# The second expert gather of a PEER layer regrouped as 16 tokens by 8 experts, summed on the column quarters of TensorE

## The edit

For v alone, slot j of a group now brings the 8 experts of 16 tokens: slot j = 4a + q (a = 0, 1; q = 0 to 3) holds tokens 32q + 16a to 32q + 16a + 15, each with its 8 experts, so that a partition is a pair of token and expert. The weights then stand down the partitions, and the stationary matrix of a slot is 128x32: the weights, each in the column of its token. Four slots of one a (`QUAD`) write to the four quarters of 32 partitions of `y`, one matmul each for a half of 512 columns. For the sample group the old assignment stays, with 32 columns, all in the first quarter.

The indices and the weights of a group have to be turned for it. DVE spreads both with a mask (`turn`, one 128x256 instruction into `apart`), PE multiplies them with two constant matrices (256 and 8 columns, into a PSUM bank of its own, `turned`), and ACT copies the result to `vidx` (indices) and `spread` (stationary matrices). The 8 diagonals fall away. The steps stand 3, 2 and 1 quarters ahead of the group's first v gather. Since the turning takes indices and weights together, the v gathers of a group can only be issued when its weights are known, which is new: `V_LAG` is 10 instead of 5. `V_EARLY` is 1.5 instead of 0.75. One PSUM bank goes from the dense products to `turned` (`NACC` 5). v rows are set free by fours.

```diff
-NACC = 6
+NACC = 5
...
-V_EARLY, V_LAG = 0.75, 5
-DOTS_LAG, DIAG_LAG, SUMS_LAG = 2, 1, 2
+QUAD = 4
+V_EARLY, V_LAG = 1.5, 10
+DOTS_LAG, TURN_LEAD, SUMS_LAG = 2, 3, 2
...
-            def expert_sums(s):
+            def turn(g):
+
+                pe.wait_ge(s_apart, g + 1)
+                if g == 0:
+                    pe.wait_ge(s_mask, 1)
+                else:
+                    pe.wait_ge(s_spread, g)
+                pe.matmul(turned[:, 0:SLOT * 32], apart[g % 2][:, P:2 * P], to_rows, start=True, stop=True)
+                pe.matmul(turned[:, 256:256 + SLOT], apart[g % 2][:, 0:P], to_gather, start=True, stop=True).then_inc(s_turned, 1)
+
+            def expert_sums(g, a):
...
-                pe.wait_ge(s_diag, s + 1)
+                pe.wait_ge(s_spread, g + 1)
...
-                pe.wait_ge(s_vt[j], 16 * (g + 1))
+                for j in range(QUAD * a, QUAD * a + QUAD):
+                    pe.wait_ge(s_vt[j], 16 * (g + 1))
                 for h in range(2):
-                    mm = pe.matmul(y[:, h, :], diag[:, s % NDIAG, :], vt_row[j][:, h * 512:(h + 1) * 512],
-                                   start=first, stop=True, skip_group_check=True)
+                    for q in range(QUAD):
+                        j = QUAD * a + q
+                        rows = slice(32 * q, 32 * q + 32) if g < GROUPS else slice(0, 32)
+                        mm = pe.matmul(y[rows, h, :], spread[g % NTURN][:, 32 * j:32 * j + 32], vt_row[j][:, h * 512:(h + 1) * 512],
+                                       start=first and (g < GROUPS or q == 0), stop=True, skip_group_check=True)
                 mm.then_inc(s_vrd, 1)
...
-            def diagonal(s):
+            def turn(g):
...
+                if g >= NTURN:
+                    act.wait_ge(s_vidxread, g - NTURN + 1)
+                act.wait_ge(s_turned, g + 1)
+                act.copy(vidx[g % NTURN], turned[:, 256:256 + SLOT]).then_inc(s_vidx, 1)
+                act.copy(spread[g % NTURN], turned[:, 0:SLOT * 32]).then_inc(s_spread, 1)
...
+            def turn(g):
+
+                dve.wait_ge(s_wcol, g + 1)
+                if g >= 2:
+                    dve.wait_ge(s_turned, g - 1)
+                dve.tensor_tensor(apart[g % 2].rearrange("p (t s k) -> p t s k", t=2, s=16),
+                                  known[:, g % NWEIGHTS, :, :].unsqueeze(2).to_broadcast([P, 2, 16, SLOT]),
+                                  sixteenth.unsqueeze(1).unsqueeze(3).to_broadcast([P, 2, 16, SLOT]), ALU.mult).then_inc(s_apart, 1)
...
-                    pool.wait_ge(s_vrd, SLOT * (g - 1) + j + 1)
+                    pool.wait_ge(s_vrd, 2 * (g - 1) + j // QUAD + 1)
+                if g < GROUPS:
+                    pool.wait_ge(s_vidx, g + 1)
```

More of the change, by code:

```diff
@@ L274 @@
            for t in range(TILES + 1)]
-NWEIGHTS, NINDEX, NDIAG = 24, 15, 16
-assert all(s // SLOT + NWEIGHTS > (k - WEIGHTS_LAG) // PARTS + 1 for k, slots in enumerate(V_AT) for s in slots)
-assert all(s // (2 * SLOT) + NINDEX > k // 8 + 1 for k, slots in enumerate(V_AT) for s in slots)
+V_FROM = [next(k for k, slots in enumerate(V_AT) if SLOT * g in slots) for g in range(GROUPS + 1)]
+NWEIGHTS, NINDEX, NTURN = 26, 3, 3
+assert all(g + NWEIGHTS > (V_FROM[g] + 4) // PARTS + 2 for g in range(GROUPS))
+assert all(V_FROM[g] - TURN_LEAD > PARTS * g + WEIGHTS_LAG for g in range(GROUPS))
 A_H = 0
@@ L289 @@
 A_Y = A_HCUR + 2 * D
-A_DIAG = A_Y + 4 * D
-A_STAGE = A_DIAG + 2 * D
+A_SPREAD = A_Y + 4 * D
+A_TURN = A_SPREAD + NTURN * SLOT * 32
+A_STAGE = A_TURN + 768 + 64
 A_CAND = A_STAGE + 4 * NKEYS
@@ L390, in peer_program @@
         ysum, xin, gt2p, gfin = [area(A_Y + i * D, D) for i in range(4)]
-        diag = area(A_DIAG, NDIAG * P, NDIAG)
+        spread = [area(A_SPREAD + i * SLOT * 32, SLOT * 32) for i in range(NTURN)]
+        apart = [area(A_TURN + i * 2 * P, 2 * P) for i in range(2)]
+        to_rows = area(A_TURN + 512, SLOT * 32)
+        column, sixteenth, to_gather = area(A_TURN + 768, 32), area(A_TURN + 800, 16), area(A_TURN + 816, SLOT)
         stage = [area(A_STAGE + a * 2 * NKEYS, 2 * NKEYS) for a in range(2)]
@@ L404, in peer_program @@
         w_s = pk[:, 32:40]
-        wcol = [pk[:, 296 + SLOT * i:296 + SLOT * (i + 1)] for i in range(NWEIGHTS)]
+        known = pk[:, 296:296 + 2 * SLOT * NWEIGHTS].rearrange("p (g t k) -> p g t k", g=NWEIGHTS, t=2)
+        wcol = [known[:, i, 1, :] for i in range(NWEIGHTS)]
         keyi, posi, pos2 = pku[:, 0:32], pku[:, 32:48], pku[:, 48:80]
@@ L408, in peer_program @@
         eidx = [pku[:, 88 + TOPK * a:88 + TOPK * (a + 1)] for a in range(NINDEX)]
+        vidx = [pku[:, 88 + TOPK * NINDEX + SLOT * a:88 + TOPK * NINDEX + SLOT * (a + 1)] for a in range(NTURN)]
         s_c, s_par, s_x, s_const, s_conv0 = sem("s_c"), sem("s_par"), sem("s_x"), sem("s_const"), sem("s_conv0")
@@ L1307, in _ @@
                     weights(g)
-                if DIAG_LAG <= k < len(V_AT) + DIAG_LAG:
-                    for s in V_AT[k - DIAG_LAG]:
-                        diagonal(s)
+                if k + TURN_LEAD - 2 in V_FROM:
+                    turn(V_FROM.index(k + TURN_LEAD - 2))
                 if k % 8 == 5 and k // 8 + 1 <= HEADS:
@@ L1647, in chunk @@
                     gains(3 * DC, prm("g2"))
+                    sieves()
                 for c in range(DC):
@@ L1803, in _ @@
                         shares(head)
+                if k + TURN_LEAD in V_FROM[0:GROUPS]:
+                    turn(V_FROM.index(k + TURN_LEAD))
                 if k - 1 in TILE_AT[0:TILES]:
@@ L1841, in gather_u @@
                     pool.wait_ge(s_urd, SLOT * (g - 1) + j + 1)
-                gather(u_row[j], X["u_tab"], indices(g, j), s_u[j], {})
+                head_over = g < GROUPS and g % 2 and j == SLOT - 1
+                gather(u_row[j], X["u_tab"], indices(g, j), s_u[j], {"engine_sem": s_idxread} if head_over else {})
             def gather_v(g, j):
@@ L1847, in gather_v @@
                 else:
-                    pool.wait_ge(s_vrd, SLOT * (g - 1) + j + 1)
-                head_over = g < GROUPS and g % 2 and j == SLOT - 1
-                gather(vt_row[j], X["v_tab"], indices(g, j), s_vt[j], {"engine_sem": s_idxread} if head_over else {})
+                    pool.wait_ge(s_vrd, 2 * (g - 1) + j // QUAD + 1)
+                if g < GROUPS:
+                    pool.wait_ge(s_vidx, g + 1)
+                idx = vidx[g % NTURN][:, j:j + 1] if g < GROUPS else eidx_s[:, j:j + 1]
+                gather(vt_row[j], X["v_tab"], idx, s_vt[j], {"engine_sem": s_vidxread} if g < GROUPS and j == SLOT - 1 else {})
             def clear_keys(ch):
```

53 lines of the change are left out of this document (37 added, 16 removed).

## The computation

```python
def peer(h, w_pq, sub_keys, u_tab, v_tab):
    q = (hf @ w_pq).reshape(n, PEER_HEADS, 2, PEER_DHALF)
    s = jnp.einsum('nhsd,hskd->nhsk', q, sub_keys)
    sv, si = lax.top_k(s, PEER_TOPK)
    cand = sv[:, :, 0, :, None] + sv[:, :, 1, None, :]
    ...
    fv, fp = lax.top_k(cand, PEER_TOPK)
    eidx = jnp.take_along_axis(cidx, fp, axis=-1)        # n x 128 experts
    g = jax.nn.softmax(fv, axis=-1)
    ...
    u = jnp.take(u_tab, ec, axis=0)
    act = jax.nn.gelu(jnp.einsum('cd,ced->ce', hc, u), approximate=False)
    wgt = gc * act
    vr = jnp.take(v_tab, ec, axis=0)
    return jnp.einsum('ce,ced->cd', wgt, vr)
...
    x2 = x1 + gt2 * peer(h2, ...)                        # then the final norm
```

## Where the time went without the edit

| | us |
|---|---|
| median of 3 runs | 2138.61 |
| lowest and highest run | 2133.48, 2144.41 |
| the profiled execution's own time | 2134.49 |
| its span, first to last instruction | 2132.7 |

### Its profile

The page is one execution under the profiler, slowest core; times in us unless marked ns, Lnnn a source line. Parts: engine busy times, 40 slices in busy tenths (PEclk is TensorE's granted clock), DMA queues, the critical chain, the costliest instruction groups (busy, mean ns, idle before and its releaser), DMA issues. The chain is left out here.

```text
span 2132.7 us, 22914 instructions
## 1 busy us (share of the span) xinstructions
PE 1835.9 (86%) x6802; PEld 1112.6 (52%) x6802; DVE 1213.9 (57%) x3052; ACT 639.4 (30%) x1850; POOL 1126.1 (53%) x1046
## 2 busy tenths in 40 slices
PE   6989999788976879899887998888888888888888
PEld 5877888666654556677665643333333333233333
DVE  3365101487888887668775555555555555555531
ACT  2446101233553443112233232222232222322122
POOL 0000000154644455556566677777777777777773
PEclk9999999989998899899999999999999999999999
DMA  9754345699988679899999999999999999999996
GB/s 350 270 190 152 128 148 169 212 383 362 353 293 303 234 278 340 330 355 377 377 354 370 388 383 409 402 391 396 378 409 398 387 388 374 396 405 377 381 393 238
DMA packets 203594, 704.95 MB, mean 331 GB/s; under 512 B 22696, under 2 KB 32240, under 8 KB 203184
## 3 DMA queue, kind: packets, MB, share of 16 engines
q0 software_dynamic: 149760, 545.33, 67.0%
q1 hardware_dynamic: 53712, 158.16, 21.0%
HBM read 692.84 MB, written 12.64 MB: 331 GB/s over the span
## 5 line engine op out<-in xcount | busy, mean ns | idle before, releaser
L1002 PE MATMUL y<-arena 128*128 128x512 f32 x2080 | 980.5, 609 | 165.5 <-DMA arena<-in_v_tab,pku 123.2
L1825 POOL DMA_INDIRECT arena<-in_u_tab,pku x520 | 570.6, 1097 | 727.2 <-DVE pku L1752 330.2
L1700 DVE CUSTOM_DVE_ANT_0 arena<-arena 128x1024 f32<-128x1024 f32 x520 | 625.0, 1224 | 445.6 <-DMA arena<-in_u_tab,pku 437.7
L1002 PEld LDWEIGHTS y<-arena 128*128 128x128 f32 x2080 | 379.0, 192 | 706.5 <-issue 600.8
L726 PE MATMUL acc<-arena 128*128 128x256 f32 (+1 forms) x2816 | 639.3, 384 | 14.2 <-DVE arena L1383 7.6
L1825 POOL DMA_INDIRECT arena<-in_v_tab,pku x520 | 552.6, 1063 | 179.0 <-issue 126.0
L726 PEld LDWEIGHTS acc<-arena 128*128 128x128 f32 x2816 | 536.5, 191 | 130.3 <-issue 42.5
L1279 ACT ACTIVATE arena<-const,pk 128x128 f32<-128x128 f32 x520 | 164.9, 387 | 0.0
L1267 ACT ACT_TABLE_LOAD x37 | 47.5, 1283 | 237.7 <-issue 197.6
L1270 ACT ACTIVATE pk<-pk 128x1 f32<-128x1 f32 x520 | 103.5, 281 | 2.1
L1267 ACT ACTIVATE pk<-pk 128x8 f32<-128x8 f32 x65 | 13.5, 208 | 299.8 <-issue 279.2
(11 more groups left out here) (197 smaller groups left out, 1180.7 us busy)
## 6 DMA issues: line engine op xcount, KB each, us to landing
arena<-w_mod SPq DMA_DIRECT2D x48, 512.0 KB, 5.6
arena<-w_pq SPq DMA_DIRECT2D x32, 512.0 KB, 6.6
arena<-w_xr SPq DMA_DIRECT2D x20, 512.0 KB, 9.0
arena<-w_qk SPq DMA_DIRECT2D x20, 512.0 KB, 7.3
arena<-w_gr SPq DMA_DIRECT2D x20, 512.0 KB, 5.5
arena<-w_rnn SPq DMA_DIRECT2D x16, 640.0 KB, 4.0
arena<-in_u_tab,pku POOLq DMA_INDIRECT x520, 7.1
arena<-in_v_tab,pku POOLq DMA_INDIRECT x520, 6.6
```

Of the source, the lines that this page charges most:

```text
L1002: mm = pe.matmul(y[:, h, :], diag[:, s % NDIAG, :], vt_row[j][:, h * 512:(h + 1) * 512], start=first, stop=True, skip_group_check=True)
L1700: dve.tensor_tensor_reduce(u_row[j], u_row[j], hcur[tile % 2], 1.0, 0.0, ALU.mult, ALU.add, dots[g % 2][:, j:j + 1]).then_inc(s_urd, 1)
L1825: pool.indirect_dma_start(out=row, out_offset=None, in_=table, in_offset=bass.IndirectOffsetOnAxis(ap=idx, axis=0), **more).then_inc(signa ...
```

## Expected

DMA and POOL's issuing were taken to bound the stage after 1200 us, with 72 us of DMA time idle beside the dense part; terms summed to -29 us, giving 2110 us (2092 to 2127), 8 in 10 from 2072 to 2165.

## Timing with the edit

Run time went down by 1.9%.

| | before | after |
|---|---|---|
| median of the runs on one chip, us | 2136.57 (10 runs) | 2098.04 (9 runs) |
| lowest and highest, us | 2127.37, 2144.41 | 2083.72, 2104.85 |
| the profiled execution's own time, its span, us | 2134.49, 2132.7 | 2109.87, 2108.1 |

The ratio is 0.981, with a 95% interval of 0.978 to 0.984: 1.9% faster, 38.5 us, where -29 us (a ratio of 0.986) was forecast. The profiled execution of after was 12 us above the median of its runs, so its trace shows 25 of the 38.5 us.

What follows compares the result with a forecast made beforehand.

Steps and rivals of the forecast that it cites:

- v gathers leave the last stage: After the dense part: 85 fewer v gathers at 1.30 us each, -110 us, bounds -105 to -116.
- the new waits of that stage: Last stage: POOL sometimes held at v gathers until `vidx` is ready, +5 us, bounds 0 to +40.
- dense part: +67, PE -4, `turn` +2, tile 0 +3: Beside dense work: 85 added gathers +67 us, cheaper PE sums -4, DVE's turning +2, tile 0 finishing earlier +3.
- one bank less: Dense products: losing one PSUM bank costs 0, bounds 0 to +5, since no shown wait named a bank.
- the end, sample group: Very end: waits for buffers freed by fours +5 us; the sample group's sums at lower clock +3 us.
- So that stage goes at the pace of the gathers, DMA and POOL's issuing together: After 1200 us: transfers and POOL's issuing set the pace, 1.37 us a gather; PE, 82% busy, is not late.
- 0.75 x 1.73 = 1.30 us before, 1.5 x 0.43 = 0.65 now: PE's sums per quarter beside the dense part, before and after; relief priced at -4 us, bounds -19 to 0.
- two thirds of the idle time absorbed: 600 to 800 us: two thirds of 33 us idle DMA time filled by moved gathers; 43 us absorbed in all.
- the first rival: All absorbable idle time filled, PE's 19 us count, no new wait: -71 us, about 2068 us; chance 0.10.
- The slower rival: POOL held at each group's first v gather, 1 us lost for each of 64 groups: 2169 us; chance 0.18.
- the signs named: If right: dense part ends 50 to 80 us later, PE about 25% busy after 1200 us, DMA share 0.9 from 600 to 900.
- one sign of being wrong: Another time for one 512 KB gather, which the changed order of rows could bring.

Runs made afterwards that it cites:

- e1_before_five_banks: Kernel before with five PSUM banks instead of six for the dense products (NACC 5): 2147.46 us, ratio 1.0049.
- the shift alone: Kernel before with V_EARLY 1.5 and V_LAG 10 instead of 0.75 and 5, old diagonals and sums kept: 2097.06 us, ratio 0.979.
- the shift with a lag of 5: Kernel before with V_EARLY 1.5, V_LAG kept at 5, and without POOL's counting instruction ahead of each gather: 2083.63 us, ratio 0.974.
- e5_half_v_rows: Kernel after with v gathers of 2 KB rows instead of 4 KB, sums using that half twice: 2090.93 us in one execution.
- e9_rows_in_psum: Kernel before with V_EARLY 1.5, V_LAG 5, and hidden rows copied to PSUM for DVE's dot products after the dense part: 2061.25 us, ratio 0.962.

## Looking back

### Why the prediction was right, and where it was not

The direction, the range and the mechanism held: idle transfer time beside the dense part was filled by gathers taken out of the last stage. That the sum came as close as it did is luck: its largest errors cancel, +30 and -31 us. Against the trace's -24.6 us:

| term | forecast | measured | from |
|---|---|---|---|
| v gathers leave the last stage | -110 (85 x 1.30) | -79.6 (77 x 1.03) | quarters 140 to 250 |
| the new waits of that stage | +5 | in the line above, some 9 | POOL's idle time, 0.019 x 484 |
| dense part: +67, PE -4, `turn` +2, tile 0 +3 | +68 | +36.8 | quarters 0 to 140 |
| one bank less | 0 (0 to +5) | +9.5 (7 to 10 alone) | first u gather; `e1_before_five_banks` |
| the end, sample group | +8 | +8.7 | quarter 250 to the end |
| sum | -29 | -24.6 | |

**The pace of the last stage was misread.** The step that failed is "So that stage goes at the pace of the gathers, DMA and POOL's issuing together", and the price of 1.30 us built on it. Half the bytes of v did not raise the pace, so the transfers had no part in it. The 1.30 was the middle between POOL's bare 1.24 us and the 1.37 of before, as if the gathers that stay kept their pace; but a dot product lengthens the gather beside it, and the 484 that stayed took 1.42 us each instead of 1.36. The mean gather from 1400 to 1900 us went from 1.059 to 1.100 us, and to (211.4 + 179.9) / 361 = 1.084 in the shift alone, which has no regrouping:

```profile
L1825 POOL DMA_INDIRECT arena<-in_v_tab,pku x197 | 211.4, 1073 | 60.0 <-issue 45.1 <-PE y L1002 14.9
L1825 POOL DMA_INDIRECT arena<-in_u_tab,pku x164 | 179.9, 1097 | 50.0 <-issue 36.3 <-PE y L1002 13.7
```

Why it rose stays open. The share of u gathers, each with a dot product, rose from 39 to 45% (144 of 367, 160 of 352), which would fit. But the shift with a lag of 5 has the same 45% and the mean of before, (216.1 + 173.0) / 369 = 1.054 us:

```profile
L1825 POOL DMA_INDIRECT arena<-in_v_tab,pku x203 | 216.1, 1065 | 61.9 <-issue 36.0 <-PE y L1002 25.9
L1825 POOL DMA_INDIRECT arena<-in_u_tab,pku x166 | 173.0, 1042 | 50.6 <-issue 50.6
```

Nor does a gather that leaves the stage have one price. Between quarters 140 and 250 it took 1.03 us with it from before to after, 1.19 to the shift alone (91.4 us, 77 gathers), 1.33 to the shift with a lag of 5 (98.1 us, 74 gathers), and 1.81 from 1.5 to 1.75 in the kernel after (41.7 us, 23 gathers), each by one execution of a kernel. So -110 was too much for the pair that was forecast, and its lower bound of 1.24 us a gather no bound; but 1.03 is no rule either.

**PE's relief was reckoned against the wrong load.** The step "0.75 x 1.73 = 1.30 us before, 1.5 x 0.43 = 0.65 now" is right in its two costs, but it sets the relief against the load of before. With the shift, the old form would have cost 1.5 x 1.73 = 2.6 us in every quarter, and PE is then full from 900 to 1100 us, as the shift alone shows. Measured so, the relief is 25.5 us, where -4 (bounds -19 to 0) stood. The +67 beside it is about what the shift alone costs (895.6 - 833.3 = 62.3 us): two thirds of the idle time absorbed was true of a kernel whose PE is not relieved. With PE's share taken away, more was absorbed, as the first rival ("more of it") had it: its dense part, 56 - 19 + 2 = +39, is near the +36.8 measured, its last stage is not. A part that only pays together with another has to be priced in the state that the other leaves.

**The bank.** "No wait shown names a bank" overlooked one: PE's wait of 2.4 us for ACT, ahead of a dense product at 407 us, was in the trace of before and is a wait for a bank, on the path to the first gather.

**What held.** Four products run at a time: sums between dense products, in PE's timeline of after:

```profile
909.47 5.51 PE L739 MATMUL acc<-arena 128*128 128x264 f32 x15
914.91 1.92 PE L1028 MATMUL y<-arena 128*32 128x512 f32 x16
916.76 3.60 PE L739 MATMUL acc<-arena 128*128 128x264 f32 x15
```

From 914.91 to 916.76 it is 1.85 us for four gathers, 0.46 each, near the forecast's 0.43, and the dense product behind starts where they end, so changing the form costs no gap, as the earlier trace rows had it. The rule that the Trainium skill has on this (TensorEngine Tiling (Array Packing), Key Properties), a drain at each change of the mode, shows in none of these rows. Four products of 0.433 us one behind the other would be 1.73 us, so the two changes of form together cost at most 0.12. The 0.46 us a gather hold only where the granted clock is near the full one (see below). The end, three rows of its timeline:

```profile
2054.66 3.64 PE L1028 MATMUL y<-arena 128*32 128x512 f32 x16 [3.99 <-DMA arena<-in_v_tab,pku]
...
2059.16 0.94 POOL L1890 DMA_INDIRECT arena<-in_v_tab,pku  x1 [2.97 <-PE y L1028]
...
2083.20 16.13 PE L1028 MATMUL y<-arena 128*32 128x512 f32 x32 [3.46 <-DMA arena<-in_v_tab,pku]
```

POOL waits 2.97 us for a four, where 1 to 3 us were forecast, seven such waits sum to 17.4 us (15 forecast), and the sample group's sums are 16.13 us long against 13.97 in the earlier trace rows (+2.2, +3 forecast). The slower rival, POOL held for `vidx`, did not come: from 1300 to 1900 us its waits for ACT are

```profile
POOL arena L1890 <- ACT pku L1318: 1.5, 5, 0.3
```

and the chain that makes the indices ends in time. Of the signs named, the dense part's end came 46 us later (quarter 140 at 1289.6 instead of 1243.3), a little under the 50 to 80; PE was 38% busy instead of 25%, at a lower clock. The DMA share reached 0.94 and 0.96 but only 0.84 from 700 to 800 us. And one sign of being wrong came in part: a gather took POOL another time than before, 1.100 us in the mean.

### What to carry to other kernels

Ask of a stage full of gathers whether the issuing engine or the transfers set its pace: add up the issuer's busy time and its gaps, and if they fill the stretch, a DMA share of 1.00 doesn't make the transfers the bound, though their own limit can lie close behind, here 4%. Move work by a number in the schedule, alone, before a new data layout is built for it: here that gave the whole gain, and the layout paid only once PE had become the bound. A long DVE instruction with both inputs in SBUF lengthens the gathers that GpSimd issues beside it; one input in a free PSUM bank took that away, 22 us for two copies.

### What the runs showed of the hardware

- One indirect gather of 128 rows costs POOL 0.94 us and 0.30 us between two where DVE doesn't lengthen it, for rows of 4 KB as for rows of 2 KB (the row below, of `e5_half_v_rows`); beside DVE's two-input instructions single ones take up to 1.99 us, and the means of the groups shown are 1.04 to 1.20 us.

```profile
1502.70 0.95 POOL L1890 DMA_INDIRECT arena<-in_v_tab,pku  x1 [0.30 <-issue]
```

- Transfers of 4 KB rows ended at 408 GB/s and a share of 1.03 by the profile (`e9_rows_in_psum`), and no 100 us of any run, from 400 us on, show more than 410; 392 GB/s at 1.01 was still POOL's pace.
- Made four times cheaper, PE's sums left it 38% busy after the dense part, and the granted clock fell from 1.00 in the earlier trace rows to 0.61, nearer the lower of its two levels (1.2 and 2.4 GHz). A four's sums then took 3.64 us instead of 1.92, which gave a third of the saving (6.92 to 1.92 us) back. In the kernel after that was nearly harmless until the end, where POOL waits for them.
